# Alternate loads of a weight stream issued from a second engine's DMA queue

## The edit

From number 15 on, every other load (15, 17, ... 105, 46 in all) is issued by ScalarE on its own queue; the others, and the last five, stay on SyncE. ScalarE's issues stand at fixed places of its program: a helper issues all of its loads whose slot is free once a given number of products is done, waiting for each in turn. The place and size of each transfer, the ring and the semaphores for landing stay as they were. Loads 17 and 19 wait for `e_done` on ScalarE too.

```diff
+BY_ACT = range(SLOTS, len(CHUNKS) - 5, 2)
...
             for n, w in enumerate(WIDTHS):
-                if n >= SLOTS:
+                if n not in BY_ACT:
+                    if n >= SLOTS:
+                        sp.wait_ge(products, n - SLOTS + 1)
+                    if n == SLOTS + 1:
+
+                        sp.wait_ge(e_done, 1)
+                    sp.dma_start(ring[:, n % SLOTS, 0:w], stream[OFFSETS[n]:OFFSETS[n + 1]].rearrange(
+                        "(p w) -> p w", w=w)).then_inc(landed[n % SLOTS], 16)
+                if n - SLOTS + 1 == DONE[0, "ffn_both", len(STRIPS0) - 1]:
+
                     sp.wait_ge(products, n - SLOTS + 1)
...
+            issued = [0]
+
+            def loads_until(done):
+
+
+                while issued[0] < len(BY_ACT) and BY_ACT[issued[0]] - SLOTS + 1 <= done:
+                    n = BY_ACT[issued[0]]
+                    issued[0] += 1
+                    act.wait_ge(products, n - SLOTS + 1)
+                    if n in (SLOTS + 2, SLOTS + 4):
+
+                        act.wait_ge(e_done, 1)
+                    act.dma_start(ring[:, n % SLOTS, 0:WIDTHS[n]], stream[OFFSETS[n]:OFFSETS[n + 1]].rearrange(
+                        "(p w) -> p w", w=WIDTHS[n])).then_inc(landed[n % SLOTS], 16)
+
             def split_hi(j):
 
                 n = SPLIT[j]
+                if j >= HI_SLOTS:
+                    loads_until(SPLIT[j - HI_SLOTS] + 1)
                 act.wait_ge(landed[n % SLOTS], 16 * (n // SLOTS + 1))
...
                 else:
+                    loads_until(DONE[0, "down", 1])
                     squares(0)
...
+                    loads_until(DONE[1, "kv", 0])
                     move_kv()
+                    loads_until(DONE[1, "q", 0])
                     move_q()
+                    loads_until(DONE[1, "u", 0])
                     move_u()
...
                     for i in range(len(ffn)):
+                        loads_until(DONE[1, "ffn_gate", i])
                         gate_silu(i)
                         if i:
+                            loads_until(DONE[1, "ffn_up", i - 1])
                             move_hidden(i - 1, hT, s["hT_ready"])
...
+            loads_until(len(CHUNKS))
```

More of the change, by code:

```diff
@@ L310, in _ @@
             for n, w in enumerate(WIDTHS):
-                if n >= SLOTS:
-                    sp.wait_ge(products, n - SLOTS + 1)
[L313 to L318, removed]
+                if n not in BY_ACT:
[6 more added lines that the diff above has]
+                if n - SLOTS + 1 == DONE[0, "ffn_both", len(STRIPS0) - 1]:
+                    sp.wait_ge(products, n - SLOTS + 1)
                     sp.dma_start(fgain[:], final_gain).then_inc(fgain_in, 16)
@@ L526, in _ @@
                     exps(0)
+                    loads_until(DONE[1, "gate", 0])
                     tanh(0)
@@ L529, in _ @@
                     move_heads(0, oT, s["heads_moved"])
+                    loads_until(DONE[1, "gate", 1])
                     tanh(1)
+                    loads_until(DONE[1, "attn", 0])
                     for h in range(2):
@@ L534, in _ @@
                              ).then_inc(s["mT_ready"], 1)
+                    loads_until(DONE[1, "out", 0])
                     squares2(0)
```

## The program it belongs to

```python
for l in range(DEPTH):                      # DEPTH = 2
    h = rmsnorm(x, norm_mix[l])
    proj = h @ w_in[l]                      # 1024 x (512 pool + 512 q + 256 k, v)
    a = multiscale_pool(u, pool_w[l], pool_scale[l]) @ w_branch_pool[l]
    q, k = rope(q, pos), rope(k, pos)
    b = swa_sink_attention(q, k, v, sinks[l]) @ w_branch_attn[l]
    gates = jax.nn.sigmoid(h @ w_gate[l] + b_gate[l])
    g_a, g_b = gates[..., :D_MODEL], gates[..., D_MODEL:]
    x = x + (g_a * a + g_b * b) @ w_out[l]
    h2 = rmsnorm(x, norm_ffn[l])
    x = x + (jax.nn.silu(h2 @ w_ffn_gate[l]) * (h2 @ w_ffn_up[l])) @ w_ffn_down[l]   # D_FF = 2816
return rmsnorm(x, norm_final)
```

## The kernel as it stood

| | |
|---|---|
| time, median of 3 | 358.43 us (356.84 to 358.55) |
| profiled execution, own time | 360.25 us |
| span of its slowest core | 357.8 us (cores 352.3 to 357.8 us) |
| TensorE matmuls busy | 312.0 us, 87% |
| VectorE busy | 160.9 us, 45% |
| ScalarE busy | 141.7 us, 40% |
| bytes moved by DMA | 115.80 MB, mean 324 GB/s |
| SyncE's queue (q1) | 113.91 MB, 94.3% of 16 engines' span |
| ScalarE's queue (q10) | 1.64 MB, 1.5% of 16 engines' span |
| chain that ended last | PE 52%, DMA 34%, DVE 5% |

### Its profile

The page is one execution under the profiler, slowest core; times in us unless marked ns, Lnnn a source line. Parts: engine busy times, 40 slices in busy tenths (PEclk is TensorE's granted clock), DMA queues, the critical chain, the costliest instruction groups (busy, mean ns, idle before and its releaser), DMA issues.

```text
span 357.8 us, 3551 instructions; the slowest of 8 cores (352.3 to 357.8 us)
## 1 busy us (share of the span) xinstructions
PE 312.0 (87%) x1437; PEld 183.2 (51%) x1437; DVE 160.9 (45%) x165; ACT 141.7 (40%) x144; POOL 35.3 (10%) x41
## 2 busy tenths in 40 slices
PE   8499989979988999999999999998997666667675
PEld 3263467756663788888988864432332212222112
DVE  1322754965978679888998730221110000000003
ACT  2403675557475577777777242220021010102001
POOL 3332850170000000000000004000000000000000
PEclk9999999989999999999999999999999999999999
DMA  7999999999999999999999999999999999999961
GB/s 182 320 338 347 344 334 347 334 344 334 320 345 336 340 344 333 338 348 334 343 325 346 342 322 348 346 340 337 335 340 343 338 342 323 346 335 345 313 231 41
DMA packets 17225, 115.80 MB, mean 324 GB/s; under 512 B 2021, under 2 KB 2405, under 8 KB 4410
## 3 DMA queue, kind: packets, MB, share of 16 engines
q1 hardware_dynamic: 16418, 113.91, 94.3%
q10 hardware_dynamic: 664, 1.64, 1.5%
q0 software_dynamic: 128, 0.03, 0.0%
HBM read 115.32 MB, written 0.26 MB: 323 GB/s over the span
## 4 chain that ended last, share of the span: by engine, by line
PE 52%; DMA 34%; DVE 5%; POOL 3%; ACT 2%; issue 2%; SPq 1%; POOLq 0%; DVEq 0%; ACTq 0%
DMA ring<-stream 34%; PE psum L592 11%; PE psum L594 11%; PE psum L593 11%; PE psum L626 10%; PE psum L583 3%; DVE ring_lo L1115 3%; PE psum L573 2%; ACT w_hi L338 2%; SPq L316 1%; POOL turn_cos L1040 1%; PE psum L762 1%; POOL turn_sin L1041 1%; POOL k_rot L1049 1%; PE psum L732 1%
## 5 line engine op out<-in xcount | busy, mean ns | idle before, releaser
L1115 DVE TENSOR_TENSOR ring_lo<-ring,w_hi 128x2048 fp32r<-128x2048 f32 x47 | 108.5, 2320 | 31.3 <-ACT w_hi L338 30.9
L338 ACT ACTIVATE w_hi<-ring 128x2048 fp32r<-128x2048 f32 x47 | 89.6, 1916 | 40.4 <-PE psum L594 32.3
L626 PE MATMUL psum<-ring,nT 128*64 128x512 f32 (+2 forms) x288 | 61.4, 553 | 16.6 <-DMA ring<-stream 16.4
L592 PE MATMUL psum<-w_hi,n_lo 128*128 128x512 f32 (+1 forms) x120 | 46.7, 389 | 1.9 <-DVE n_lo L1123 1.9
L626 PEld LDWEIGHTS psum<-ring,nT 128*64 128x64 f32 x288 | 19.8, 136 | 51.5 <-issue 48.0
L594 PE MATMUL psum<-w_hi,n_hi 128*128 128x512 f32 (+1 forms) x120 | 45.5, 380 | 0.0
L593 PE MATMUL psum<-ring_lo,n_hi 128*128 128x512 f32 (+1 forms) x120 | 45.5, 379 | 0.0
L1300 DVE SCALAR_TENSOR_TENSOR gate<-psum,rstd,gate 128x512 f32<-128x512 f32 (+2 forms) x9 | 6.3, 703 | 56.6 <-PE psum L626 56.0
L626 PE MATMUL psum<-ring,hT 128*64 128x512 f32 (+1 forms) x100 | 21.3, 552 | 9.9 <-DMA ring<-stream 9.9
L615 PE MATMUL psum<-ring,nT 128*128 128x512 f32 (+1 forms) x64 | 25.1, 543 | 5.1 <-DMA ring<-stream 5.0
L592 PEld LDWEIGHTS psum<-w_hi,n_lo 128*128 128x128 f32 x120 | 22.6, 188 | 8.3 <-DVE n_lo L1123 2.7
(11 more groups left out here) (198 smaller groups left out, 324.8 us busy)
## 6 DMA issues: line engine op xcount, KB each, us to landing
ring<-stream SPq DMA_DIRECT2D x100, 1024.0 KB, 25.3
ring<-stream SPq DMA_DIRECT2D x9, 768.0 KB, 31.0
ring<-stream SPq DMA_DIRECT2D x2, 512.0 KB, 30.6
con<-consts ACTq DMA_DIRECT2D x1, 608.0 KB, 15.3
x<-x_main SPq DMA_DIRECT2D x1, 512.0 KB, 5.8
poolw<-pool_w ACTq DMA_DIRECT2D x1, 512.0 KB, 19.9
xe<-x_extra ACTq DMA_DIRECT2D x1, 256.0 KB, 10.7
ring<-stream SPq DMA_DIRECT2D x1, 256.0 KB, 26.6
```

The lines of the kernel that those rows point to most:

```text
L338: return nc.scalar.activation(dst, src, ACT.Copy, scale=scale)
L592: nc.tensor.matmul(out, lhs_lo[:, k, :], hi, start=start, stop=False)
L626: mm = nc.tensor.matmul(psum[h * HALF:(h + 1) * HALF, bank, 0:width], lhs(k), w[:, 2 * i + h, :], start=k == k_first, stop=k == k_last)
L1115: nc.vector.tensor_tensor(ring_lo[n % SLOTS][:, 0:WIDTHS[n]], ring[:, n % SLOTS, 0:WIDTHS[n]], w_hi[:, j % HI_SLOTS, 0:WIDTHS[n]].bitcast( ...
```

## Measured

Change in run time: +1.0%.

The changed kernel takes 362.37 us (median; 360.07 to 370.25) against 358.70 us of the kernel before in the same comparison: ratio 1.010, 95% interval 1.007 to 1.013, so about 1% slower. The profiled execution took 360.24 us, at the low end of its runs, and its longest span is 357.8 us, as before; what differs has to be read from the clock and from the order of the work.

The account below looks back on a forecast made before the run. The prediction took the weight stream through the DMA engines as the bound: 343 us plus start, tail and slower microseconds made 358. The change's terms summed to 0, perhaps plus 0.5 us, giving 358.5 us, range 354.5 to 363.5.

Parts of the forecast that it names:

- The weight stream sets the end: Whole kernel: 115.8 MB of loads at about 338 GB/s take 343 us; start, tail and slower microseconds fill up to 358.
- The blocking of SyncE's issues late in the kernel is worth 0 us: Late in the kernel: 2.5 us issues on one full queue go with two, gaining 0 us, as DMA engines never idled.
- Some 18 issues of 0.33 us on ScalarE cost nothing: From 100 to 210 us: ScalarE's issues, 6 us in all, are covered by 15 us of outstanding loads.
- Neighbouring loads land together, the earlier one up to 3 us late: Two queues served in turn: earlier load up to 3 us later, total not delayed, perhaps 0.5 us in the tail.
- The strongest way to end slower: Interleaved streams cut 338 to 332 GB/s, or late loads use up 15 us reserve: about 364 us; slower overall 0.28.

## Review

### Why the prediction's number held and its mechanism did not

The prediction was 358.5 us, with no change as the likeliest outcome. The kernel took 362.4 us, ratio 1.010 (1.007 to 1.013). That is inside the range of 354.5 to 363.5 us, and a loss of 1% that is clear of the noise. The upper end of the range had been set by mechanisms that did not occur, so that the time fell inside it is in part luck.

**The main cause.** In layer 1, where TensorE waits for weights, the two queues deliver the loads out of the order in which they are used. On one core SyncE's loads landed 41.7 us after issue and ScalarE's 24.0 us. TensorE therefore works on two loads at a time, with pauses of up to 4.01 us before a matmul where they had been 2.6 us at most on the same core between 260 and 330 us, and it comes to the end with a backlog: seven of eight cores need 19.5 to 32.6 us from their last pause to the end, where every core of the kernel before needs 7.9 us. On four of the cores this backlog meets a granted clock of 0.81. The trace shows what that costs: of two cores that had the same ten loads to do from 329.9 us on, the one at full clock took 17.25 us and ended at 353.6 us, the one at 0.81 took 21.03 us and ended at 357.8 us. The difference of 3.8 us is about the size of the loss (3.7 us), and the time is that of the slowest core, so one core with both is enough. This is read between the cores of one execution, whose longest span, 357.8 us, is that of the kernel before; the loss shows in the medians. Over seven executions of the changed kernel, core by core, the 8 cores with a mean clock of 0.975 or more have a median span of 352.9 us and the 17 under 0.945 have 357.5 us; each of the seven has a core of the second kind.

What is shown by experiment:
- with the two queues in layer 0 alone the ratio was 1.002 (0.998 to 1.006), so the cost needs the two queues in layer 1;
- one load moved over to ScalarE's queue brought the landing times on one core from 17.7 us apart to 7.5 us, shortened the backlog and gave 1.0025 (0.998 to 1.007), although the clock stayed low; one load moved the other way gave 1.013 (1.009 to 1.017) on the same chip. So it is how the loads are shared between the queues, and not that there are two, that costs the time;
- idle products in TensorE's pauses, with the order of loads left alone, gave a clock of 1.00 on all eight cores between 300 and 330 us and a ratio of 1.001 (0.997 to 1.006), though TensorE had more to do. This ratio is the weaker evidence: compared without any core at a low clock, up to half a per cent remains, and where a pair of cores was held at 0.81 in layer 0 (six executions of six on one chip) the kernel with the idle products was some 9 us or more behind the kernel before.

What is not shown: with the two queues in layer 1 alone the ratio was 1.013 (1.004 to 1.021), but only a pair of cores at a mean clock of 0.89 to 0.90 was late there, and the other six ended at 351.6 to 356.2 us, as in the kernel before. The falls to 1.2 GHz follow pauses in the traces, and cost nothing where TensorE waits for the next load anyway: the four cores that had only these ended at 352.5 to 354.9 us. What brings the level of 0.81 to the last 50 us is open. It holds while TensorE has no pause; filling the pauses before it went with its absence, in one trace.

**Point by point.**
- *The weight stream sets the end.* Right for the kernel before. It stopped being true with the change: the chain of waits leaves the DMA at 329.9 us on the slowest core, 28 us before the end of the span. The rest hung on this assumption.
- *The blocking of SyncE's issues late in the kernel is worth 0 us.* Right. Issues of 2.5 us became 0.33 us, and the rate stayed at 339 to 342 GB/s.
- *Some 18 issues of 0.33 us on ScalarE cost nothing.* Right: there were 18 issues of 0.334 us between 100 and 210 us, TensorE was busy for all of 140 to 180 us, and the ratio was 1.002 with the two queues in layer 0 alone.
- *Neighbouring loads land together, the earlier one up to 3 us late; this delays single products and not the total, perhaps 0.5 us in the tail.* This step failed, in size and in consequence. It took the two queues to be equally long. SyncE's had six loads outstanding when ScalarE's got its first, both are served at the same pace, and so a distance stays: 17.7 us on the slowest core, 5.9 to 18.5 us on the eight, not 3. And it took it that a load that comes late delays only its own products. It left a backlog at the end, which is worked off at TensorE's pace, and at a clock of 0.81 the same ten loads took 21.03 us in place of 17.25. The cost was about 3.7 us and not 0.5.
- *The strongest way to end slower: a rate 1.5 to 2% lower, or a reserve of 15 us of outstanding loads used up.* The 364 us named for it were close to the measured time, but by luck: the rate is unchanged and the DMA engines are busy throughout. The second half did happen in a variant: with the odd loads on ScalarE's queue from number 1 on, load 1 came 11.9 us late and the stream ran dry in places (323 GB/s).

My first theory after the result also has to be mended. I expected that with less unequal queues the work would come in single loads and at full clock. It did not; the time came back with a shorter backlog, at a low clock. What remains open is how much of the 1% is backlog and how much clock: either repair alone takes away most of it, and the interval of the moved load (up to 1.007) just meets that of the changed kernel. Queues of equal length from the start without a spoilt start were not tried. Nor is it shown what sets a core's backlog, as two cores with landing times only 5.9 and 6.2 us apart have one too, or what sets the distance when a load is taken from ScalarE's queue: it hardly grew, perhaps because that queue runs empty. Idle products in the kernel before were not tried either.

### What to carry to other kernels

Two queues on the same DMA engines add no bandwidth to a stream that keeps the engines busy; what they change is the order of arrival. If one queue has a head start, it keeps it, so split an ordered stream only if nothing waits for single pieces, and compare the issue-to-landing times of the two. Where TensorE waits for data, a lower clock is first hidden in the waits. On one core, from 260 to 330 us, 20.5 us of idle time in 19 waits for loads before went with a clock of 0.98, and 20.1 us in 11 waits after with 0.90; yet this core ended at 353.6 us, before 355.8. The clock costs time where a backlog is left to work off, so look at the granted clock behind the last wait for data, on every core.

### What the runs showed of the hardware

A granted clock of 0.81 over long stretches appeared on some cores at a time. With two queues in layer 0 alone, core 2 had it for 100 us and more, with TensorE busy nearly all the time:

```profile
100.00:200.00 100.00, 99.28 (x400) 80.12 (x400) 76.77 (x52) 64.42 (x48) 0.00 (x0) 0.81 1.00 340
```

and so had cores 3, 6 and 7, while the four others stood near 1.00. The four ended at 356.6 to 357.6 us, the others at 352.0 to 355.2: after 250 us they had the full clock again and caught up most of it where the others waited for loads. In the changed kernel cores 2, 3, 6 and 7 had it in the last 50 us, where it falls on the backlog, and from about 300 us on, while TensorE still had pauses. The kernel before has cores with a mean clock under 0.945 too, in 4 of ten executions on one chip and in 14 of 18 on another. The Trainium skill, "TensorE: Matmul & The Clock Gate", section "Seeing it yourself", tells of a peak-current limit that holds a whole die at 13/16, which is 0.81; the level agrees, but these traces show two cores of a die at it and the other two not.
